# Four token tiles projected together at the start of a transformer layer, and the last tile's keys earlier

### What is the reference?

```python
h = _rmsnorm(x, norm_mix_pre[l])
proj = h @ w_in[l]                       # 1024 -> 512 q, 512 k, 512 v, 512 u
q = _rope(proj[..., :512] ...)           # 4 heads x 2 components x 64
k = _rope(proj[..., 512:1024] ...)
v = proj[..., 1024:1536] ...
u = proj[..., 1536:]
o_attn = _diff_attention(q, k, v, lam)   # causal; softmax of component 0 minus lam times that of 1
o_pool = _multiscale_pool(u, pool_w[l], pool_scale[l])   # windows of 2, 4, 8 and 16 tokens
mixed = jnp.concatenate([o_attn, o_pool], axis=-1) @ w_out[l]
x = x + _rmsnorm(mixed, norm_mix_post[l])
m = _rmsnorm(mem, norm_mem[l])
ckv = (m @ w_ckv[l])                     # keys and values of the memory
... cross-attention, then x = x + _rmsnorm(square(relu(h @ w_up)) @ w_down, norm_mlp_post)
```

### Which lines change?

Tiles 0 to 3 are begun together. The host packs, for each of the 8 chunks of the contraction, the key weights (256 KB) and x of four tiles (256 KB) into one 512 KB piece. The keys of the four tiles are made chunk by chunk in four banks, the first chunk's high-by-high products before the low halves are there; then the values of the four tiles chunk by chunk, with key transposes between chunks, then the own queries, then the pool input with the query transposes amid it. The loop over tiles begins at tile 4. Warm-up matmuls go from 14 to 21. At the end, tile 15's keys are projected in tile 14's place (with tile 14's transpose amid them), tile 15 is rotated before the loop ends, its values come last, and GpSimd's two subtractions (half of mT_lo, the first weight unit's low half) go to VectorE. Banks and buffers move accordingly. The diff, cut to its core:

```diff
-Q_AFTER, U_AFTER = 2, 3
+TOGETHER = 4
+Q_AFTER = U_AFTER = TOGETHER - 1
+KEY_TRANSPOSE_AFTER = {1: 0, 3: 1, 6: 2}
+QUERY_TRANSPOSE_AFTER = {3: 0, 5: 1}
...
+WARM_UP = 21
+LAST_VALUES = 4
...
+        w_raw = [head_raw[:, :, :BANK], v_raw[:, :, BANK:], *[keys_raw[:, :, BANK:2 * BANK]] * 2]
+        xs_raw = head_raw[:, :, BANK:]
+        xs_hi = [place(f"xs_hi_{k}", KEYS, k * S + S // 2, TOGETHER, P, dtype=F32R) for k in range(KD)]
+        xs_lo = [place(f"xs_lo_{k}", KEYS, k * S + S // 2 + BANK, TOGETHER, P, dtype=F32R) for k in range(KD)]
...
         def k_bank(t):
-            return 5 if t == 1 else 0
+            return (2, 0, 1, 3)[t] if t < TOGETHER else 5 if t == TILES - 1 else 0
 
         def v_bank(t):
-            return 4 if t == 1 else 1
+            return 4 + t if t < TOGETHER else 4 if t == TILES - 1 else 1
...
                 sp.dma_start(gain_mix_pre[:], a["norm_mix_pre"]).then_inc(gain_in, 16)
-                tile_load(0)
                 for k in range(KD):
-                    if k == KD // 2:
-                        tile_load(1)
-                    sp.dma_start(w_raw[W_K][:, k], a["w_in"][W_K][:, k]).then_inc(first_w_in[k], 16)
+                    sp.dma_start(head_raw[:, k], a["head"][k]).then_inc(head_in[k], 16)
...
                 w_load(W_V)
...
-                    sp.dma_start(own_raw[:, ks], a["own_xT"][:, ks]).then_inc(own_in[n], 16)
+                for t in range(2):
+                    table_load(t)
+                row_load(("key", 1))
...
+                row_load(("key", 2))
+                for n in range(4):
+                    ks = slice(2 * n, 2 * n + 2)
+                    sp.dma_start(own_raw[:, ks], a["own_xT"][:, ks]).then_inc(own_in[n], 16)
+                row_load(("key", 3))
                 w_load(W_Q)
...
-                pool.wait_ge(mT_hi_done, 1)
-                pool.tensor_tensor(mT_lo[:, :KD // 2], mem_raw[:, :KD // 2], f32(mT_hi[:, :KD // 2]), ALU.subtract
-                                   ).then_inc(mT_lo_done, 1)
-                pool.wait_ge(ring_hi_done, 1)
-                pool.tensor_tensor(ring_lo[ring_slot(0)], raws[raw_slot(0)], f32(ring_hi[ring_slot(0)]), ALU.subtract
-                                   ).then_inc(ring_lo_done, 1)
...
+                for k in range(KD):
+                    w_split(W_K, (k,))
+                    act.activation(xs_hi[k], by_block(xs_raw[:, k]), ACT.Copy).then_inc(xs_hi_done, 1)
...
+                w_split(W_V, range(4))
+                row_square(("key", 1))
+                w_split(W_V, range(4, KD))
+                row_square(("key", 2))
+                for n in range(4):
+                    own_split(n)
+                row_square(("key", 3))
+                k_high(0)
+                w_split(W_Q, range(2))
+                k_high(1)
+                w_split(W_Q, range(2, 5))
+                k_high(2)
+                w_split(W_Q, range(5, KD))
+                act.wait_ge(own_lo_done, 4)
+                for t in range(TOGETHER):
+                    value_rows_copy(t)
+                k_high(TOGETHER - 1)
+                act.wait_ge(own_rows_in, 32)
+                for n in range(2):
+                    square(STAT["own", n], own_rows[:, n], own_rows[:, n])
+                square(STAT["own", 2], own_rows[:2 * HALO, 2], own_rows[:2 * HALO, 2], 2 * HALO)
+                w_split(W_U)
+                x_split(TOGETHER)
+                row_square(("key", TOGETHER))
+                for r in range(2):
+                    q_high(r)
...
+                        act.wait_ge(value_mm, A_STEPS)
+                        act.activation(o_n[:, 0], ps[:, O_BANK], ACT.Copy).then_inc(o_copied, 1)
+                        k_high(t)
...
                             act.activation(mT_hi[:, ks], mem_raw[:, ks], ACT.Copy).then_inc(mT_hi_done, 1)
...
+                        k_high(t + 1)
+                    if t == TILES - 1:
+                        exps((0, 1, 0))
+                    value_rows_copy(t)
...
+                    w_low(W_K, (k,))
+                    dve.wait_ge(xs_hi_done, k + 1)
+                    dve.tensor_tensor(xs_lo[k], by_block(xs_raw[:, k]), f32(xs_hi[k]), ALU.subtract).then_inc(xs_lo_done, 1)
                 w_low(W_V)
-                for t in range(TILES):
-                    if t == Q_AFTER:
-                        w_low(W_Q)
-                    if t == U_AFTER:
...
+                k_rotate(0)
+                k_rotate(1)
+                k_low(0)
+                k_rotate(2)
+                w_low(W_Q, range(2))
+                k_low(1)
+                k_rotate(3)
+                for n in range(4):
+                    own_low(n)
+                w_low(W_Q, range(2, 4))
+                k_low(2)
+                w_low(W_Q, range(4, KD))
+                k_low(3)
+                w_low(W_U)
+                dve.wait_ge(small_in, 16 * 7)
+                dve.wait_ge(q_mm, KD)
+                for r in range(2):
+                    rotate(ROTATION["q", r], Q_BANK[r], STAT["own", r], own_cos[:, r], own_sin[:, r])
+                diagonal(diag[:, 0], STAT["own", 0])
+                diagonal(diag[:, 1], STAT["own", 1])
+                diagonal(diag[:2 * HALO, 2, :2 * HALO], STAT["own", 2], 2 * HALO)
...
+                        k_low(t)
+                        k_rotate(t + 1)
+
+                def mT_low(n):
+                    ks = slice(n * 4, n * 4 + 4)
+                    dve.wait_ge(mT_hi_done, n + 1)
+                    dve.tensor_tensor(mT_lo[:, ks], mem_raw[:, ks], f32(mT_hi[:, ks]), ALU.subtract
+                                      ).then_inc(mT_lo_done, 1)
...
+                mT_low(0)
+                k_low(TILES - 1)
+                row_max((0, 1, 0))
+                mT_low(1)
+                low(0)
...
+                def together(what, bank, k, done):
+
+                    for t in range(TOGETHER):
+                        last = product(pe, ps[:, bank(t)], xs_hi[k][:, t], xs_lo[k][:, t], w_hi[what][k], w_lo[what][k],
+                                       start=(k == 0), stop=(k == KD - 1))
+                        if k == KD - 1:
+                            last.then_inc(done, 1)
+                    return last
+
+                def first_chunk_keys():
+                    pe.wait_ge(w_hi_done, 1)
+                    pe.wait_ge(xs_hi_done, 1)
+                    for t in range(TOGETHER):
+                        pe.matmul(ps[:, k_bank(t)], xs_hi[0][:, t], w_hi[W_K][0], start=True, stop=False)
+                    pe.wait_ge(w_lo_done, 1)
+                    for t in range(TOGETHER):
+                        pe.matmul(ps[:, k_bank(t)], xs_hi[0][:, t], w_lo[W_K][0], start=False, stop=False)
+                    pe.wait_ge(xs_lo_done, 1)
+                    for t in range(TOGETHER):
+                        pe.matmul(ps[:, k_bank(t)], xs_lo[0][:, t], w_hi[W_K][0], start=False, stop=False)
+
+                def last_keys():
+                    pe.wait_ge(exp_done, A_CHUNKS)
+                    project(TILES - 1, W_K, k_bank(TILES - 1), k_mm, range(LAST_KEYS))
+                    k_transpose(TILES - 2)
+                    project(TILES - 1, W_K, k_bank(TILES - 1), k_mm, range(LAST_KEYS, KD))
+
                 def queries():
+                    pe.wait_ge(rope_done, ROTATION["k", 2] + 1)
                     for k in range(KD):
                         pe.wait_ge(own_lo_done, k // 2 + 1)
...
+                        if k == KD // 2:
+                            k_transpose(TOGETHER - 1)
...
-                    pe.wait_ge(q_lo_done, 2)
+                    pe.wait_ge(v_copied, TOGETHER)
                     for k in range(KD):
                         pe.wait_ge(w_lo_done, KD * W_U + k + 1)
                         for g in range(GROUPS):
                             cols = slice(g * P, (g + 1) * P)
                             last = product(pe, ps[:, U_BANK[g], :OWN], w_hi[W_U][k][:, cols], w_lo[W_U][k][:, cols],
                                            own_hi[:, k], own_lo[:, k], start=(k == 0), stop=(k == KD - 1))
+                        if k in QUERY_TRANSPOSE_AFTER:
+                            r = QUERY_TRANSPOSE_AFTER[k]
+                            n = ROTATION["q", r]
+                            pe.wait_ge(rope_done, n + 1)
+                            transpose_rotated(Q_BANK[r], rotated[n % 2]).then_inc(qT_mm, 1)
...
+                first_chunk_keys()
+                for k in range(1, KD):
+                    pe.wait_ge(w_lo_done, k + 1)
+                    pe.wait_ge(xs_lo_done, k + 1)
+                    together(W_K, k_bank, k, k_mm)
+                for k in range(KD):
+                    pe.wait_ge(w_lo_done, KD * W_V + k + 1)
+                    last = together(W_V, v_bank, k, v_mm)
+                    if k < KD - 1:
+                        last.then_inc(xs_used, 1)
+                    if k in KEY_TRANSPOSE_AFTER:
+                        k_transpose(KEY_TRANSPOSE_AFTER[k])
+                queries()
```

(116 more changed lines are left out.)

151 lines of the change are left out of this document (47 added, 104 removed).

### What did one profiled run look like?

How to read it: one execution, slowest core, us unless ns; L and a number is a source line. 1 busy time by engine, 2 the same in 40 slices (tenths; PEclk the granted TensorE clock), 3 DMA queues, 4 the chain that set the end, 5 groups by cost and what they waited for, 6 DMA issues and landing times.

```text
span 629.3 us, 8684 instructions; the slowest of 8 cores (608.2 to 629.3 us)
## 1 busy us (share of the span) xinstructions
PE 608.4 (97%) x3496; PEld 537.6 (85%) x3496; DVE 374.0 (59%) x537; ACT 309.6 (49%) x507; POOL 41.7 (7%) x85
## 2 busy tenths in 40 slices
PE   5999999999999999779999999999999999999996
PEld 5788898888888888668888899998989999899994
DVE  3676726545566545789765776664775464554624
ACT  4577612234355434556676484563663543534422
POOL 0003000000010000400000210000000100000001
PEclk8888888888899999989999999999999999999999
DMA  7997305232214312133049647333375556556401
GB/s 187 313 294 226 87 33 154 87 122 72 72 52 132 102 71 68 67 134 134 1 139 292 238 132 272 104 131 133 134 250 190 180 184 214 187 174 226 136 0 67
DMA packets 26455, 91.14 MB, mean 145 GB/s; under 512 B 7952, under 2 KB 8976, under 8 KB 19632
## 3 DMA queue, kind: packets, MB, share of 16 engines
q1 hardware_dynamic: 26416, 90.60, 44.7%
HBM read 89.54 MB, written 1.05 MB: 144 GB/s over the span
## 4 chain that ended last, share of the span: by engine, by line
PE 89%; DMA 4%; DVE 3%; SPq 2%; ACT 1%; issue 0%; DVEq 0%; POOLq 0%; POOL 0%; ACTq 0%
PE banks L153 26%; PE banks L154 26%; PE banks L155 26%; PE banks L1441 3%; DMA raws<-in_stream 2%; PE banks L1421 2%; DMA keys_raw<-in_w_in 2%; PE banks L1422 2%; PE banks L1431 2%; PE banks L1398 1%; SPq L463 1%; DVE mT_lo L1190 1%; PE banks L1567 0%; DVE kst L1000 0%; DVE rotated L984 0%; DVE ring_lo L1198 0%
## 5 line engine op out<-in xcount | busy, mean ns | idle before, releaser
L1198 DVE TENSOR_TENSOR ring_lo<-raws,ring_hi 128x2048 fp32r<-128x2048 f32 x51 | 115.5, 2289 | 37.5 <-ACT ring_hi L725 37.5
L153 PE MATMUL banks<-w_lo,x_hi 128*128 128x512 f32 x256 | 109.5, 428 | 5.6 <-DVE w_lo L948 5.6
L155 PE MATMUL banks<-w_hi,x_lo 128*128 128x512 f32 x256 | 107.0, 418 | 0.0
L154 PE MATMUL banks<-w_hi,x_hi 128*128 128x512 f32 x256 | 106.9, 418 | 0.0
L725 ACT ACTIVATE ring_hi<-raws 128x2048 fp32r<-128x2048 f32 x52 | 97.9, 1914 | 9.7 <-DMA raws<-in_stream 7.6
L153 PE MATMUL banks<-hT_lo,ring_hi 128*128 128x256 f32 x304 | 86.0, 283 | 0.0
L155 PE MATMUL banks<-hT_hi,ring_lo 128*128 128x256 f32 x304 | 86.0, 283 | 0.0
L154 PE MATMUL banks<-hT_hi,ring_hi 128*128 128x256 f32 x304 | 86.0, 283 | 0.0
L153 PEld LDWEIGHTS banks<-w_lo,x_hi 128*128 128x128 f32 x256 | 53.2, 208 | 16.6 <-issue 5.5
L155 PEld LDWEIGHTS banks<-w_hi,x_lo 128*128 128x128 f32 x256 | 53.1, 207 | 11.1
L154 PEld LDWEIGHTS banks<-w_hi,x_hi 128*128 128x128 f32 x256 | 53.3, 208 | 10.0
(11 more groups left out here) (221 smaller groups left out, 1186.4 us busy)
## 6 DMA issues: line engine op xcount, KB each, us to landing
raws<-in_stream SPq DMA_DIRECT2D x52, 1024.0 KB, 6.4
x_raw<-in_xT SPq DMA_DIRECT2D x16, 512.0 KB, 5.0
x_row<-in_x SPq DMA_DIRECT2D x16, 512.0 KB, 5.3
keys_raw<-in_w_in SPq DMA_DIRECT2D x12, 512.0 KB, 11.2
keys_raw<-in_w_in SPq DMA_DIRECT2D x8, 256.0 KB, 9.3
own_raw<-in_own_xT SPq DMA_DIRECT2D x4, 288.0 KB, 13.2
own_rows<-in_own_x SPq DMA_DIRECT2D x1, 1024.0 KB, 10.7
x_row<-in_mem SPq DMA_DIRECT2D x2, 512.0 KB, 4.7
```

What stands on the lines that cost most here:

```text
L153: pe.matmul(out, w_hi, x_lo, start=start, stop=False)
L154: pe.matmul(out, w_hi, x_hi, start=False, stop=False)
L155: return pe.matmul(out, w_lo, x_hi, start=False, stop=stop)
L1198: dve.tensor_tensor(ring_lo[ring_slot(j)], raws[raw_slot(j)], f32(ring_hi[ring_slot(j)]), ALU.subtract).then_inc(ring_lo_done, 1)
```

### How fast was the old version?

| | |
|---|---|
| time before, slowest core, median of 3 | 617.21 us (614.51 to 618.18) |
| span of the profiled execution, slowest core (core 2) | 629.3 us, mean granted clock 0.946 |
| span of core 4 in the same execution | 613.1 us, mean granted clock 0.991 |
| TensorE (PE) busy, core 2 | 608.4 us (97%) |
| VectorE (DVE) busy | 374.0 us (59%) |
| ScalarE (ACT) busy | 309.6 us (49%) |
| GpSimd (POOL) busy | 41.7 us (7%) |
| transfers | 91.14 MB, mean 145 GB/s |

### What happened to the run time?

Run time went down by 1.4%.

The changed kernel took 609.53 us, the median of 4 runs (608.06 to 610.33). The kernel before took 616.29 us (4 runs, 614.51 to 618.18; the 617.21 above is the median of the first three). The ratio on record is 0.9863, with a 95% interval of 0.9834 to 0.9893. The two medians alone give 0.9890, which lies within that interval too: the gain is 6.8 us by the medians and 8.4 by the ratio.

What follows compares the result with a forecast made beforehand. TensorE was taken to bound the kernel, so only its idle or slow time could be won. From 617.2 us, less 4 at the head and 5.5 at tile 15, plus 2.5 before tile 4, came 610.2; range 603 to 617.

Steps and rivals of the forecast that it cites:

- The direction: Whole kernel: faster by over 1% at chance 0.54, within 1% at 0.36, slower by over 1% at 0.10.
- the last tile's mechanism: At tile 15: VectorE is late with key halves because its instructions stretch beside GpSimd's subtractions, 5.25 us for 1024 columns.
- The two terms of the start: Before tile 4: 4 us gained in the head, 2.5 us lost between the values and tile 4.
- The end of the projections: At tile 15: 5.5 us gained of 5.8 us TensorE waiting and 1.2 us of low clock.
- The head: First 20 us: 4 us gained of 8.7 through an earlier first piece and seven more warm-up matmuls.
- TensorE would wait for the second 512 KB piece: In the head: each piece feeds only 12 matmuls, 2.6 us, so TensorE waits for the second, near 12 us.
- The stretch before tile 4: Between values and tile 4: TensorE idles 4 to 5 us instead of 2, a loss of 2.5.
- The wait for the pool weights' halves: Between values and tile 4: the pool weights' split behind the queries, part of the 4 to 5 us idle.
- The query rotations and diagonals: Between values and tile 4: two query rotations and diagonals in the same row, part of the 4 to 5 us idle.

### Why was the prediction right, and where its terms were off?

The forecast was 610 us with a range of 603 to 617, and the kernel took 609.5 us. It was the sum of three terms: 4 us won at the start of the kernel, 5.5 won where tile 15, the last, is projected, and 2.5 lost between the values and tile 4. The direction and the last tile's mechanism held. The two terms of the start were both too small, and that the sum came within 1 us is partly luck: the start as a whole was forecast at 1.5 us and gave 3.0, and tile 15 was forecast at 5.5 and gave 4.7.

**Main cause.** The kernel became faster by 6.8 us in the medians (ratio on record 0.9863) since TensorE idles less in two places: its first projection matmul came at 7.90 us instead of 12.06 (core 4), and at tile 15 it waited 1.2 us for VectorE instead of 1.8 and 4.0. With the change at tile 15 alone the ratio was 0.9924, 4.7 us, and with the change at the start alone 0.9952, 3.0 us. The start wins some 6 us by 20 us and loses more than half of it again before tile 4.

**The end of the projections, forecast as 5.5 us: held, by the mechanism named.** The reasoning was that VectorE is late with tile 15's key halves because its instructions stretch beside GpSimd's, and that both the move off GpSimd and the earlier rotation remove TensorE's waits. The median core got from tile 6's pool matmul to the first memory keys in 135.8 us instead of 141.9, 6.1 us less; in the time of the slowest core it was 4.7. A part of the difference may lie on the slowest core itself: in the changed kernel that was core 1, with 138.8 us for the stretch, and with the change at tile 15 alone core 7, with 138.7. On both VectorE stood before the transfer of the memory's rows with tile 15's rotation queued behind it (2.06 and 1.79 us), and TensorE waited 3.25 and 2.98 us. With GpSimd's two subtractions moved to VectorE and nothing else, a rotation's last addition went from 2.52 to 0.69 us and the subtraction of 1024 columns from 5.25 to 1.23, and the stretch shrank by 2.6 us; a new wait of 3.08 us, for a weight unit's low half that VectorE now makes later, kept it from more. The other 3.5 are left for the earlier order of tile 15. In the kernel before, VectorE's 5.25 us began at 245.53 and ended 1.1 us behind GpSimd's instruction (245.10 + 4.60), about its own duration when alone. By the Trainium skill, SBUF — State Buffer, section "SBUF: two separate sides", VectorE with two inputs in the buffer and a GpSimd instruction that reads the buffer share a pair of ports, and whichever starts first holds it for its whole instruction while the other is blocked. The trace agrees as far as it goes: both stretched instructions read two operands from the buffer, both began 0.4 us behind GpSimd's, and both ended about their own duration behind it.

**The head, forecast as 4 us of 8.7: too small.** The 8.7 us were 6.1 of waiting and 2.6 of low clock in the first 20 us. The step that failed was that TensorE would wait for the second 512 KB piece near 12 us. On core 4 that piece was being split at 8.68 us; the wait came at the third piece and was 0.62 us. Matmuls ran from 7.90 instead of 12.06, waited 0.7 us in all to 20 us, and the clock stayed at 1.00, where it had been 0.62 and 0.70. That is 4.2 us earlier, 2.6 us of clock regained (2.94 busy us at 0.62 and 5.00 at 0.70) and 0.7 lost: 6.1 us. Counted in projection matmuls, 48 had begun by 20 us instead of 23; 25 at 0.227 us each are 5.7 us. (The 12 matmuls of one piece, put at 2.6 us, come to 2.5 by 17 in 5.00 us at 0.70; in the changed kernel 12 took 2.7 at full clock.)

**The stretch before tile 4, forecast as a loss of 2.5 us: too small, and one of its two waits in another place.** The wait for the pool weights' halves was named and is there, 1.85 us: ScalarE waited 4.21 us for TensorE's transpose of tile 3, with the own rows' squares and the pool weights' split queued behind that. The query rotations and diagonals, also named, cost no wait on core 4. Not foreseen was a stop amid the values: 3.31 us before the transpose of tile 1's keys, because ScalarE stood before the transfer of tile 3's rows (ended at 42.02) with tile 0's key halves queued behind it. Nor was the price of the clock, which was 0.55 and 0.59 for 4 us behind the first wait and down to 0.50 behind the second. That is 2 x 0.45 + 2 x 0.41 and 1.16 x 0.12 + 2 x 0.50 + 2 x 0.23, 3.3 us in all. With 5.2 us of waits core 4 lost 8.5 us there, where the old order had lost 2.2: a loss of 6.3 us where 2.5 were forecast. So the whole lead was gone on this core, with tile 6's pool matmul at 122.9 us against 123.1. Over all cores the new start was ahead by 2.5 us at that point (a median of 120.9 us over 16 cores against 123.4 over 22 with the old start), and the latest of these cores was at 123.0 instead of 127.3; single executions of one start differ by up to 3 us there.

**The loss was the order of two queues and not the transfers.** With ScalarE splitting tile 0's keys before squaring tile 3's rows, the own rows squared ahead of tile 3's keys, and VectorE making the own tokens' and tile 1's low halves ahead of tile 2's rotation, the kernel took 604.3 us, 5.2 less than the changed kernel (6.2 by the ratios, 0.9763 beside 0.9863), with the 16 transfer engines as busy (shares of 1.04 and 1.06 from 46 to 50 us, 0.98 and 0.89 in the changed kernel). With the first of these swaps alone no gain could be told (ratio 0.9864, 0.9818 to 0.9911): TensorE then waited up to 4.47 us one transpose later, for halves queued behind a rotation that waited for its tables. By the Trainium skill, PSUM — Partial Sum Buffer, section "Engine vs sequencer instructions", ScalarE's and VectorE's queues are strictly first in, first out. The trace agrees, as ScalarE's split of tile 0's keys began at 43.07 us, right behind the squares, though the transposed keys had been there since 37.0.

### What carries over to other kernels?

When an earlier start is bought, follow every engine's queue to the point where the old order had slack: an instruction that waits for a transfer holds all that is queued behind it, and one swap only moves the wait to the next such place. Price a wait of TensorE with the clock that may fall behind it: on core 4, 5.2 us of waits before tile 4 cost 3.3 more, and on core 0 the same two waits cost nothing more. Look at the slowest core too, as its waits can differ from those of the core that one reads. Before giving work to GpSimd, look at what VectorE runs beside it, and when taking it back, at what it then comes behind.

### What did the runs show of the hardware?

- The same kind of wait doesn't cost the same everywhere: behind 3.31 us on core 4 the clock was 0.55 and 0.59, while core 0 waited 3.30 us and core 2 2.83 us at the same place and both showed 1.00 behind it.
- A short wait can have a low clock behind it: the wait of 1.85 to 1.87 us at the pool's weights was followed by 2 us at a clock of 0.50 on cores 1, 2, 4 and 5, while cores 0 and 7 stayed at 1.00.
- Small transfers issued behind large ones landed late: tile 2's and tile 3's tables, 32 KB each, landed 7.8 to 9.6 us after their issue at 39 to 42 us, behind 2 MB of weights. VectorE rotated tile 2 only at 50.01 us; the trace names nothing that it waited for, but of what the program has it wait for there only the tables had not come by 38 us.
- With 14 warm-up matmuls the clock of core 4 was 0.85 and 0.81 from 5 to 15 us, with a wait of 2.3 us in it; with 21 it was 1.00. Core 5 waited 2.94 us with 14 and showed 1.00.
